# Router and second norm of a mixture-of-experts layer: products in another order, six scalings on GpSimd

## The edit

In the last block of the projection, the router's products for chunks 4 and 5 and its bias products stood between the two halves; the first now follow the block, the second are interleaved with the router's sums (`strip_sum`). GpSimd adds up six chunks' squares instead of seven; chunk 6 has column sums of its own. The router's sums now come ahead of `rows_of`. VectorE works out the scores before the scalings, scales chunks 0 and 1, and copies the row of 1/rms from PSUM into SBUF (`rstd_row`); GpSimd scales chunks 2 to 7. The choice of experts runs on VectorE without scalings or low parts in between. `positions` goes to `bank[3]` and comes after the turn of chunk 4 in layer 0 and of chunk 7 in layer 1 (before: of chunk 6 in both); the positions are taken after the low parts 0 to 2 in layer 0 and 0 to 5 in layer 1 (before: 0 to 3). `TOK_BANK` changes to suit.

```diff
+        rstd_row = nc.alloc_sbuf_tensor_at("rstd_row", [P, T], F32, offset=M.at)
...
-        TOK_BANK = [1, 3, 2, 4, 5, 6, 7, 4]
+        TOK_BANK = [1, 2, 0, 4, 5, 6, 7, 4]
         SQUARE_AT = [0, 1, 2, 3, 1, 2, 3, 1]
-        SUM_STEPS = 2
+        SUM_STEPS = 3
...
-                for c in range(1, 7):
+                for c in range(1, 6):
                     pool.wait_ge(n_sqc, l * KC + c + 1)
                     if c > 1:
-                        pool.wait_ge(n_acc, l * 6 + c - 1)
+                        pool.wait_ge(n_acc, l * 5 + c - 1)
                     pool.tensor_tensor(nsq[:, 0, 0:width], nsq[:, 0, 0:width], nsq[:, SQUARE_AT[c], 0:width], ALU.add).then_inc(n_acc, 1)
+
+                i = 2 * l + 1
+                pool.wait_ge(n_row, l + 1)
+                for k in range(2, KC):
+                    if k >= 4:
+                        pool.wait_ge(n_h[i], ns * (k - 3))
+                    pool.tensor_tensor(nsq[:, k % 4, 0:width], x_t[:, k, 0:width], rstd_row[:, 0:width], ALU.mult).then_inc(n_x, 1)
...
                         if b == N_WOUT - 1 and c == 0:
                             ins.then_inc(w_half, 1)
-                            pe.wait_ge(o_ev, l * KC + 6)
-                            router_strips(4)
-                            router_strips(5)
-                            pe.wait_ge(r_ce, l + 1)
-                            for t in range(nt):
-                                pe.matmul(bank[0][:, t * E:(t + 1) * E], col[0:E, 56 + t // 2:57 + t // 2].to_broadcast([E, P]),
-                                          ident[0:E, 0:E], start=True, stop=True)
...
-                pe.wait_ge(n_acc, (l + 1) * 6)
+                pe.wait_ge(o_ev, l * KC + 6)
+                router_strips(4)
+                router_strips(5)
+                pe.wait_ge(n_acc, (l + 1) * 5)
                 column_sums(bank[3], nsq[:, 0, :], 0, nt, False).then_inc(n_suc, 1)
-                pe.wait_ge(o_ev, l * KC + 7)
-                router_strips(6)
-                pe.wait_ge(n_sqc, (l + 1) * KC)
-                column_sums(bank[3], nsq[:, SQUARE_AT[7], :], 7, nt, True).then_inc(n_suc, 1)
-                router_strips(7).then_inc(r_lt, 1)
-
-                def strip_sums(l=l, nt=nt):
-
-                    pe.wait_ge(r_le, l + 1)
-                    for t in range(nt):
-                        ins = pe.matmul(bank[2][:, t * E:(t + 1) * E], logit_t[:, (t % 2) * P:(t % 2 + 1) * P],
-                                        strip_sum[:, t // 2 if ns == 2 else 2, :], start=True, stop=True)
-                    ins.then_inc(r_lg, 1)
+                for c in (6, 7):
+                    pe.wait_ge(o_ev, l * KC + c + 1)
+                    ins = router_strips(c)
+                    if c == 7:
+                        ins.then_inc(r_lt, 1)
+                    pe.wait_ge(n_sqc, l * KC + c + 1)
+                    column_sums(bank[3], nsq[:, SQUARE_AT[c], :], c, nt, c == KC - 1).then_inc(n_suc, 1)
+                pe.wait_ge(r_le, l + 1)
+                pe.wait_ge(r_ce, l + 1)
+                for t in range(nt):
+                    pe.matmul(bank[2][:, t * E:(t + 1) * E], logit_t[:, (t % 2) * P:(t % 2 + 1) * P], strip_sum[:, t // 2 if ns == 2 else 2, :],
+                              start=True, stop=True)
+                    ins = pe.matmul(bank[0][:, t * E:(t + 1) * E], col[0:E, 56 + t // 2:57 + t // 2].to_broadcast([E, P]), ident[0:E, 0:E],
+                                    start=True, stop=True)
+                ins.then_inc(r_lg, 1)
 
                 norm(2 * l + 1, width)
-                strip_sums()
...
                 for k in range(KC):
                     pe.wait_ge(n_h[2 * l + 1], ns * (k + 1))
-                    if k == 6:
-                        pe.wait_ge(n_x, (2 * l + 2) * KC)
...
-                    if k == KC - 2:
+                    if k == (4 if ns == 2 else KC - 1):
                         positions()
...
                 i = 2 * l + 1
                 dve.wait_ge(n_root, i + 1)
                 dve.reciprocal(rstd[:, 0:nt], col[:, 0:nt]).then_inc(n_rstd, 1)
+                dve.wait_ge(r_lg, l + 1)
+                ... the two instructions that make score
                 dve.wait_ge(n_bc, i + 1)
...
                 scaled(0)
                 scaled(1)
-                ... the two instructions that make score
-                scaled(2)
-                scaled(3)
+                dve.tensor_copy(rstd_row[:, 0:width], bank[7][:, 0:width]).then_inc(n_row, 1)
...
-                rank_of_four(four(bi), four(rk), four(cm), lambda d: scaled(3 + d))
+                rank_of_four(four(bi), four(rk), four(cm))
                 then(dve.tensor_scalar(rk, rk, 1.5, None, ALU.is_lt))
                 then(dve.tensor_tensor(cm, rk, bi, ALU.mult))
                 then(dve.tensor_reduce(g2.rearrange("p t g -> p (t g)"), four(cm), AX.X, ALU.add))
-                scaled(7)
-                rank_of_four(g2, gr, cmp[:, 0:nt, 0:4], lambda d: low(d - 1))
+                rank_of_four(g2, gr, cmp[:, 0:nt, 0:4])
...
-                low(3)
-                take_positions()
-                for k in range(4, KC):
+                for k in range(KC):
+                    if k == (3 if ns == 2 else 6):
+                        take_positions()
                     low(k)
```

More of the change, by code:

```diff
@@ L283, in build @@
         s_xt, s_xev = sem("s_xt"), sem("s_xev")
-        s_rw, w_half, n_acc = sem("s_rw"), sem("w_half"), sem("n_acc")
+        s_rw, w_half, n_acc, n_row = sem("s_rw"), sem("w_half"), sem("n_acc"), sem("n_row")
         part_hi = sem("part_hi")
@@ L828, in norm @@
                         if c >= 4:
-                            act.wait_ge(n_acc, l * 6 + c - 3)
+                            act.wait_ge(n_acc, l * 5 + c - 3)
                         act.activation(nsq[:, SQUARE_AT[c], 0:width], x_t[:, c, 0:width], ACT.Square).then_inc(n_sqc, 1)
@@ L1524, in positions @@
                     chosen, ne = (sel, E) if l < DEPTH - 1 else (grank, 4)
-                    pe.matmul(bank[0][:, 0:nt * ne], const2[:, C2_TRI:C2_TRI + P], chosen[:, 0:nt, :], start=True, stop=False,
+                    pe.matmul(bank[3][:, 0:nt * ne], const2[:, C2_TRI:C2_TRI + P], chosen[:, 0:nt, :], start=True, stop=False,
                               skip_group_check=True)
                     for d in range(1, nt + 1):
-                        ins = pe.matmul(bank[0][:, d * ne:(nt + 1) * ne], ones, chosen[:, 0:nt + 1 - d, :], start=False, stop=(d == nt),
+                        ins = pe.matmul(bank[3][:, d * ne:(nt + 1) * ne], ones, chosen[:, 0:nt + 1 - d, :], start=False, stop=(d == nt),
                                         skip_group_check=True)
@@ L2046, in _ @@
                 dve.reciprocal(rstd[:, 0:nt], col[:, 0:nt]).then_inc(n_rstd, 1)
+                dve.wait_ge(r_lg, l + 1)
+                dve.wait_ge(n_rstd, i + 1)
+                sc = score[:, 0:nt, :]
+                then(dve.tensor_tensor(sc, bank[2][:, 0:nt * E].rearrange("p (t e) -> p t e", e=E),
+                                       rstd[:, 0:nt][:, :, None].to_broadcast([P, nt, E]), ALU.mult))
+                dve.tensor_tensor(sc, sc, bank[0][:, 0:nt * E].rearrange("p (t e) -> p t e", e=E), ALU.add).then_inc(r_sc, 1)
                 dve.wait_ge(n_bc, i + 1)
                 def scaled(k):
-                    if k >= 4:
-                        dve.wait_ge(n_h[i], ns * (k - 3))
                     dve.tensor_tensor(nsq[:, k % 4, 0:width], x_t[:, k, 0:width], bank[7][:, 0:width], ALU.mult).then_inc(n_x, 1)
@@ L2065, in take_positions @@
                     dve.wait_ge(s_pos, l + 1)
-                    dve.tensor_copy(placed[:, 0:nt + 1, 0:ne], bank[0][:, 0:(nt + 1) * ne].rearrange("p (t e) -> p t e", e=ne)).then_inc(s_placed, 1)
+                    dve.tensor_copy(placed[:, 0:nt + 1, 0:ne], bank[3][:, 0:(nt + 1) * ne].rearrange("p (t e) -> p t e", e=ne)).then_inc(s_placed, 1)
                     dve.wait_ge(s_placed, l + 1)
@@ L2089, in _, with rank_of_four @@
                 then(dve.tensor_tensor(bi, sc, rb_row[:, :][:, None, :].to_broadcast([P, nt, E]), ALU.add))
-                def rank_of_four(values, ranks, scratch, between):
+                def rank_of_four(values, ranks, scratch):
                     then(dve.tensor_copy(ranks, const[:, C_RANK:C_RANK + ranks.shape[1] * 4].rearrange("p (n f) -> p n f", f=4)))
@@ L2097, in rank_of_four @@
                         then(dve.tensor_tensor(ranks[:, :, 0:4 - d], ranks[:, :, 0:4 - d], scratch[:, :, 0:4 - d], ALU.subtract))
-                        between(d)
                 four = lambda ap: ap.rearrange("p t (g f) -> p (t g) f", f=4)
-                rank_of_four(four(bi), four(rk), four(cm), lambda d: scaled(3 + d))
+                rank_of_four(four(bi), four(rk), four(cm))
                 then(dve.tensor_scalar(rk, rk, 1.5, None, ALU.is_lt))
```

## The computation

```python
xl = xl + mod_l[2] * (ml @ w_out[l])
hl = modulate(rms_norm(xl, norm2_g[l]), mod_l[3], mod_l[4])   # x * rsqrt(mean(x*x)) * g, then * (1 + scale) + shift
xl = xl + mod_l[5] * grouped_moe(hl, router_w, router_b, ...)

def grouped_moe(h, router_w, router_b, w_gate, w_up, w_down):
    scores = jax.nn.sigmoid(ht @ router_w)
    biased = scores + router_b
    grp_score = top_k(biased in 4 groups of 4, 2).sum(-1)
    sel_group = argmax(grp_score)
    idx = top_k(biased where in sel_group, 2)
    w = scores[idx] / sum(scores[idx])
    ... 16 experts of width 256: silu(x @ w_gate) * (x @ w_up), times the gate, @ w_down
```

## The kernel as it stood

| | |
|---|---|
| time, median of 3 runs | 970.07 us (963.74 to 971.51) |
| time of the profiled execution | 963.74 us |
| its span on the core | 961.9 us |
| PE, DVE, ACT, POOL busy | 92%, 58%, 47%, 8% of the span |
| DMA | 197.51 MB, mean 205 GB/s |

### Its profile

The page is one execution under the profiler, slowest core; times in us unless marked ns, Lnnn a source line. Parts: engine busy times, 40 slices in busy tenths (PEclk is TensorE's granted clock), DMA queues, the critical chain, the costliest instruction groups (busy, mean ns, idle before and its releaser), DMA issues. The chain is left out here.

```text
span 961.9 us, 15426 instructions
## 1 busy us (share of the span) xinstructions
PE 881.8 (92%) x6138; PEld 755.2 (79%) x6138; DVE 554.0 (58%) x824; ACT 452.5 (47%) x613; POOL 78.3 (8%) x107
## 2 busy tenths in 40 slices
PE   3799999999999789999999567999999889999986
PEld 2679867767787589999999466987678689999984
DVE  1354313247732777777777475424274658978863
ACT  1353111235522656666666337412353637766744
POOL 0102002600004000000000123003100200000000
PEclk9899999999999599999999857999999869999996
DMA  9893897791112048888888791288071219999921
GB/s 324 269 297 111 277 312 238 254 296 46 46 57 88 1 132 284 289 292 294 289 291 278 258 275 50 88 253 273 30 233 59 89 44 297 345 342 333 345 90 45
DMA packets 165444, 197.51 MB, mean 205 GB/s; under 512 B 11346, under 2 KB 152572, under 8 KB 165372
## 3 DMA queue, kind: packets, MB, share of 16 engines
q1 hardware_dynamic: 160720, 180.70, 59.0%
q10 hardware_dynamic: 3500, 11.64, 3.1%
q0 software_dynamic: 1152, 4.19, 1.3%
HBM read 187.09 MB, written 9.44 MB: 204 GB/s over the span
## 5 line engine op out<-in xcount | busy, mean ns | idle before, releaser
L2016 DVE TENSOR_TENSOR w_lo<-raw,w_hi 128x2048 fp32r<-128x2048 f32 x96 | 219.5, 2290 | 37.7 <-ACT w_hi L1015 37.2
L1015 ACT ACTIVATE w_hi<-raw 128x2048 fp32r<-128x2048 f32 x96 | 183.6, 1914 | 67.5 <-PE bank L1160 58.4
L1158 PE MATMUL bank<-h_hi,w_hi 128*128 128x512 f32 (+3 forms) x304 | 109.9, 361 | 10.6 <-DVE h_lo L1826 10.1
L1158 PE MATMUL bank<-w_hi,xg_hi 128*128 128x256 f32 x384 | 111.5, 290 | 1.4 <-DVE xg_lo L2177 1.4
L1159 PE MATMUL bank<-w_lo,xg_hi 128*128 128x256 f32 x384 | 108.8, 283 | 0.0
L1160 PE MATMUL bank<-w_hi,xg_lo 128*128 128x256 f32 x384 | 108.8, 283 | 0.0
L1160 PE MATMUL bank<-h_hi,w_lo 128*128 128x512 f32 (+3 forms) x304 | 106.4, 350 | 0.0
L1159 PE MATMUL bank<-h_lo,w_hi 128*128 128x512 f32 (+3 forms) x304 | 106.4, 350 | 0.0
L1158 PEld LDWEIGHTS bank<-w_hi,xg_hi 128*128 128x128 f32 x384 | 73.8, 192 | 1.6 <-issue 1.5
L1158 PEld LDWEIGHTS bank<-h_hi,w_hi 128*128 128x128 f32 (+1 forms) x304 | 57.9, 190 | 20.9 <-issue 8.2
L1159 PEld LDWEIGHTS bank<-w_lo,xg_hi 128*128 128x128 f32 x384 | 74.0, 193 | 0.0
(11 more groups left out here) (290 smaller groups left out, 1697.6 us busy)
## 6 DMA issues: line engine op xcount, KB each, us to landing
raw<-in_ada_w SPq DMA_DIRECT2D x48, 1024.0 KB, 9.5
raw<-in_moe_w_gate SPq DMA_DIRECT2D x32, 1024.0 KB, 6.3
raw<-in_moe_w_up SPq DMA_DIRECT2D x32, 1024.0 KB, 6.7
raw<-in_moe_w_down SPq DMA_DIRECT2D x32, 1024.0 KB, 5.8
raw<-in_w_in SPq DMA_DIRECT2D x14, 1024.0 KB, 9.4
raw<-in_w_out SPq DMA_DIRECT2D x8, 1024.0 KB, 9.2
y_rows<-y_sb ACTq DMA_DIRECT2D x16, 512.0 KB, 4.9
na_bias<-in_na_rpb SPq DMA_DIRECT2D x4, 384.0 KB, 9.4
```

Source lines behind the costliest of these rows:

```text
L1015: act.activation(w_hi[slot][:, :, :], raw[q][:, :, :], ACT.Copy).then_inc(split_hi, 1)
L1158: pe.matmul(dst, w_hi_, x_hi_, start=first, stop=False)
L2016: dve.tensor_tensor(w_lo[slot][:, :, :], raw[q][:, :, :], w_hi[slot][:, :, :].bitcast(F32), ALU.subtract).then_inc(split_lo, 1)
```

## Timing with the edit

The edit cost 0.78% of the run time.

With the change the kernel took 975.31 us (median of 7 runs, 973.03 to 979.32) beside 968.46 us before (7 runs). The ratio is 1.0078, with a 95% interval of 1.005 to 1.0104: slower by 0.8%, where 967.0 us was forecast. The profiled execution's span is 972.5 us (before: 961.9 us). TensorE's busy time rose from 881.8 to 886.2 us, GpSimd's from 78.3 to 88.0 us.

A forecast was written before the change was run, and what follows sets the result against it. Serial short steps before the first expert product were taken as the bound, with TensorE (layer 0) and weight transfers (layer 1) full behind. Gains 1.5 + 2.0 = 3.5 us, less about half a microsecond, gave 967.0 us, range 960.5 to 972.5.

The forecast's parts named there:

- The step that failed: Choice of experts on VectorE: ready some 3.5 us sooner in layer 0 and about 3 us sooner in layer 1.
- GpSimd waits: Deduction from the summed gain of both layers for waits of GpSimd: about half a microsecond.
- The other side: Strongest way to a slower kernel: VectorE slows GpSimd's scalings, feeding ScalarE late, about 974 us; over 1% slower had chance 0.03.
- The price: GpSimd beside a VectorE split: additions of width 256 at 1.3 us each instead of 0.65; scalings feared at that double price.
- the giving back: Layer 0: chunk 6's column sums (about 1 us), router products behind the block and router's sums cancel the 1.5 us spared.
- ScalarE starts to modulate: Start of modulation: about the same time as before in layer 0, about 1.2 us sooner in layer 1.
- The 1.5 us spared in the last block: Layer 0, TensorE: moving bias and router products out of the projection's last block spares about 1.5 us there.
- positions ahead of chunks 5 to 7: Layer 0, TensorE: positions delay these chunks' turns, so the gather starts only about 0.4 us sooner.
- VectorE's bookkeeping: Layer 0: rid of six scalings, it ends about 2 us sooner; the first expert product starts about 1.5 us sooner.
- GpSimd's price a chunk: Layer 0, GpSimd's scalings: about 1.3 us a chunk, which keeps step with ScalarE.
- What delays the first expert product passes on: Both layers: an earlier start of the experts passes on to the end, as TensorE or weight transfers are full behind it.

## Looking back

### Why the prediction was wrong

The forecast was 967.0 us, 0.3% below the 970.07 us known then, within 960.5 to 972.5; the kernel took 975.31 us beside 968.46 us, a ratio of 1.0078 (1.005 to 1.0104). The time stayed within 1%, to which 0.88 was given, but on the other side and outside the range.

**Main cause: while GpSimd scales chunks 2 to 7, VectorE's ranking operations wait for it.** The step that failed said that the choice of experts, without scalings and low parts between its operations, is ready some 3.5 us sooner in layer 0 and 3 us sooner in layer 1; that VectorE itself could be held up by GpSimd had no term, but for half a microsecond of "GpSimd waits". Counted from the first router product, the selection came 4.6 us later in layer 0 (36.9 instead of 32.2 us) and 1.0 us later in layer 1. Six short operations took about 1.2 us each instead of 0.2 in layer 0, and 0.65 to 0.71 us instead of 0.18 in layer 1, because each stood still until the GpSimd scaling beside it had ended. With the same scalings on GpSimd, but one operand of each ranking operation moved to PSUM, they took 0.20 to 0.23 us, the selection of layer 0 came 5.1 us sooner, and the kernel took 967.58 us, ratio to before 0.9998 (0.9973 to 1.0023): all of the loss went, though the two other costs, told below, still stood. With the scalings back on VectorE the same operations took 0.21 us too, but the ranking then took 9.7 us and the kernel 972.83 us, ratio 1.0058 (1.0035 to 1.008). The ranking of layer 0, from its start to the selection, took 9.7 us before, 11.5 us with the change and 6.1 us so: the 3.6 us that the forecast counted on were there, and the waits turned them into a loss of 1.8 us.

**The other side was named the wrong way round.** The prediction feared that VectorE slows GpSimd, and put 974 us on it. The time came near to that, but by luck, as the mechanism was another: GpSimd took 7.40 us for six scalings of width 512, 1.23 us each, and 7.42 us with the ranking in PSUM, so it hardly waited at all. The price was misread too: of the four additions of width 256 that took 5.23 us together before the change, three took 0.73 us, and only the one that met VectorE's split of 2.56 us took longer:

```profile
751.07 2.60 POOL L744 TENSOR_TENSOR nsq<-nsq 128x256 f32<-128x256 f32 x1
```

That is one wait for a whole long operation and not a double price for each. The ranking paid waits of the same kind on the other engine: there VectorE's operations were short and many, and GpSimd's long.

**TensorE's order: the giving back was sized too small.** The prediction said that ScalarE starts to modulate at about the same time in layer 0 and 1.2 us sooner in layer 1. It started 2.7 us later (24.3 instead of 21.6) and 0.4 us later. The 1.5 us spared in the last block were right: it ended 1.8 us sooner. But the sixteen products of the router's sums and bias, now ahead of the row of 1/rms, took 4.3 us, and the row itself 2.08 us instead of 1.17, at a granted clock of 0.50 instead of 0.94. Before, the two groups of eight took 1.06 us at full clock and 1.70 us at 0.52, 2.8 us together, and neither stood ahead of the row. With TensorE's order of before alone put back, the ranking of layer 0 started 2.7 us sooner and the kernel took 972.75 us, ratio to before 1.0064 (1.0038 to 1.0089). Part of the cost is the clock's: with TensorE in the order of before, the row took 1.88 us in that execution, at a granted clock of 0.56, as the clock had fallen sooner than in the trace of before.

**From selection to gather: a loop that I overlooked.** The prediction saw that positions ahead of chunks 5 to 7 delay their turns, but not that the turn of chunk 7 needs the PSUM bank of chunk 3, and so waits for low part 3. In layer 0 that part had gone behind the one-hot matrix on VectorE; in layer 1 it had gone behind the selection, and the positions stood behind the turn. From selection to gather it took 7.3 us instead of 4.9 in layer 0 and 5.4 instead of 3.5 in layer 1. Moving only the positions of layer 0 left 7.3 us; moving only low part 3 left 7.1 us; both together brought 4.9 and 3.5 us. What that costs the first expert product is 1.1 us in layer 0 (from the selection to it 17.7 instead of 16.7 us) and 1.9 us in layer 1: there it is 13.9 us before, and 15.8 us in three of the experiments, whose kernels had this loop too and whose granted clock, as before, was 0.50 all through the gather. The time with both moved, 974.57 us, does not confirm the gain, so how much of the measured loss is this loop's stays open.

**VectorE's bookkeeping did not end sooner.** The prediction let VectorE, rid of six scalings, end its bookkeeping about 2 us sooner and the first expert product of layer 0 follow 1.5 us sooner. VectorE still sets that start: in the traces before and after, the low copies begin (343.37 and 352.54) right behind the bookkeeping's last operation (343.29 and 352.46, 0.17 us each), and the first expert product follows 1.43 us behind their start. But counted from the first router product they began 5.7 us later (53.2 instead of 47.5 us). From the selection to them it took 16.3 us instead of 15.2, as a fifth low part now stood behind the one-hot matrix (3.28 us for five, 2.48 for four) and VectorE waited 0.31 us for ScalarE. That the gather starts only 10.5 us ahead of the first expert product instead of 11.8 is no gain; it is the gather that had become later.

**The sum.** In layer 0 the start of the ranking cost 2.8 us, its duration 1.8 (9.7 to 11.5) and the way from selection to first expert product 1.1 (16.7 to 17.7), together 5.7 us. In layer 1 a later start and a longer ranking cost 1.0 us and the loop 1.9, and 2.1 us came back because TensorE's clock rose during that execution's gather (13.7 instead of 15.8 us), which leaves 0.8 us.

**What was right.** GpSimd's price a chunk (1.23 us, about 1.3 forecast) keeps step with ScalarE, which modulated a chunk every 1.46 us before and after. The last block ended 1.8 us sooner. What delays the first expert product passes on: between the stretch of layer 0 and that of layer 1 lie 404.8 us before and 405.0 after, though the traces of the other kernels have 404.6 to 408.5 us there, so that a few microseconds in one trace's total are no measure of a change.

### What to carry to other kernels

Before work is moved from VectorE to GpSimd, look at what VectorE does beside it: a chain of short operations with both operands in SBUF paid one whole GpSimd operation for each link, here 1.0 us six times, while GpSimd lost nothing. Taking scalings of 0.6 us out of a chain is worth nothing if their new home holds up the chain as long as they run; one operand in PSUM freed it. And when a consumer of a PSUM bank changes its place in one engine's order, follow the bank to whoever writes it next. Then ask which wait really ends last before the work that counts: here the gather came 2.4 us later behind the selection, and the first expert product only 1.1 us.

### What the runs showed of the hardware that I had not expected

- Which engine paid was not the same in both places. A 0.2 us VectorE operation became 1.2 us beside back-to-back GpSimd operations of 1.23 us, which kept their pace. Beside a VectorE operation of 2.28 us at 301.04, two GpSimd additions that take about 1.3 us each alone took 4.81 us:

```profile
301.04 2.28 DVE L2019 TENSOR_TENSOR w_lo<-raw,w_hi 128x2048 fp32r<-128x2048 f32 x1
...
301.08 4.81 POOL L745 TENSOR_TENSOR nsq<-nsq 128x512 f32<-128x512 f32 x2 [3.46 <-ACT nsq L838]
```

- A copy from SBUF with a single input (`rank<-const`) waited too: 1.23 us, against 0.23 us when it wrote PSUM. The Trainium skill, page "SBUF — State Buffer", section "Who interferes with whom", says that copies can enter modes that use two ports, and that these contend with GpSimd; the trace fits that, though no run here sets it apart from other reasons.
- TensorE's granted clock fell to its lower level, 1.2 GHz, although the engine was busy all the time (2.50 of 2.50 us from 313.5, clock 1.00, then 5.50 of 5.50 us from 316.0, clock 0.51): what it did before the fall were sums of 1 column and router products on 16 columns of weights. In layer 1 the gather came 2.9 us later than before, but the clock, at 0.50 until then, rose to its full 2.4 GHz during the products of the gates (2.21 us instead of 3.41; 0.82 in the 2.15 us from 789.85 and 1.00 behind them), and the second gather pass took 2.12 us instead of 3.76, so the first expert product was only 0.8 us late:

```profile
789.85 2.21 PE L1654 MATMUL bank<-gates,onehot_g 128*128 128x4 f32 x16
791.92 2.12 PE L1636 MATMUL bank<-onehot_g,h_tok 128*128 128x256 f32 x16
```
